# Weight sums of the down projection formed by accumulating DMAs, with the signs of four operands turned

**Trace summary.** How to read it: one execution, slowest core, us unless ns; L and a number is a source line. 1 busy time by engine, 2 the same in 40 slices (tenths; PEclk the granted TensorE clock), 3 DMA queues, 4 the chain that set the end, 5 groups by cost and what they waited for, 6 DMA issues and landing times.

```text
span 1254.3 us, 21565 instructions
## 1 busy us (share of the span) xinstructions
PE 1222.4 (97%) x8924; PEld 1211.9 (97%) x8924; DVE 882.0 (70%) x1058; ACT 454.4 (36%) x658; POOL 629.8 (50%) x380
## 2 busy tenths in 40 slices
PE   7999999999999999999999999999999899999997
PEld 7999999999999999999999999999999899999996
DVE  6795698828646545685765587775765899889645
ACT  5613311425222234543333343433343342334322
POOL 2322112121222122456666676666666988988824
PEclk9999999999999999989999999999999999999997
DMA  9269522155154454313223322132312732242203
GB/s 329 89 148 168 112 96 65 60 122 165 47 176 138 133 163 155 113 35 98 73 77 130 102 69 85 52 102 70 101 40 99 251 127 69 103 137 69 68 2 139
DMA packets 142987, 137.24 MB, mean 109 GB/s; under 512 B 10640, under 2 KB 123408, under 8 KB 142896
## 3 DMA queue, kind: packets, MB, share of 16 engines
q1 hardware_dynamic: 141744, 135.90, 35.7%
q10 hardware_dynamic: 1152, 0.06, 0.1%
HBM read 99.02 MB, written 33.65 MB: 106 GB/s over the span
## 4 chain that ended last, share of the span: by engine, by line
PE 82%; DVE 11%; issue 4%; ACT 1%; DMA 1%; POOL 1%; SPq 0%; DVEq 0%; POOLq 0%; ACTq 0%
PE psum L939 34%; PE psum L748 29%; PE psum L997 11%; PE psum L1014 2%; DVE acc L1582 2%; DVE S L1582 2%; DVE low_of L1582 1%; DVE raw_at L1582 1%; PE psum L768 1%; DVE sc_a L1582 1%; DVE sc_b L1582 1%; DMA xs<-in_x_turned 1%; PE psum L1030 1%; PE psum L860 1%; POOL w_lo L1481 1%
## 5 line engine op out<-in xcount | busy, mean ns | idle before, releaser
L1481 POOL TENSOR_TENSOR w_lo<-stage,w_hi 128x1024 fp32r<-128x1024 f32 (+1 forms) x44 | 106.5, 2422 | 385.3 <-ACT w_hi L1072 374.1
L939 PE MATMUL psum<-low_of,w_hi 128*128 128x264 f32 x1176 | 239.1, 285 | 0.0
L939 PEld LDWEIGHTS psum<-low_of,w_hi 128*128 128x128 f32 x1176 | 182.7, 188 | 0.0
L748 PE MATMUL psum<-x_hi,w_hi 128*128 128x352 f32 x720 | 155.0, 324 | 1.1 <-DVE UP L1582 0.5
L748 PE MATMUL psum<-x_hi,w_lo 128*128 128x352 f32 x720 | 154.2, 323 | 0.0
L748 PE MATMUL psum<-x_lo,w_hi 128*128 128x352 f32 x720 | 154.2, 323 | 0.0
L1582 DVE TENSOR_TENSOR acc<-psum,acc 128x528 f32<-128x528 f32 (+2 forms) x164 | 107.4, 674 | 46.1 <-PE psum L997 36.4
L939 PE MATMUL psum<-hi_a,w_hi 128*128 128x264 f32 x672 | 137.0, 285 | 0.0
L939 PE MATMUL psum<-hi_a,w_lo 128*128 128x264 f32 x672 | 135.8, 283 | 0.0
L748 PEld LDWEIGHTS psum<-x_hi,w_hi 128*128 128x128 f32 x720 | 121.5, 188 | 2.0 <-issue 1.0
L1501 POOL TENSOR_TENSOR w_lo<-pair_y,w_hi 128x512 fp32r<-128x512 f32 x55 | 86.8, 1577 | 72.6 <-ACT w_hi L1290 66.2
(11 more groups left out here) (342 smaller groups left out, 2638.2 us busy)
## 6 DMA issues: line engine op xcount, KB each, us to landing
f_scratch<-gs SPq DMA_DIRECT2D x44, 264.0 KB, 2.1
f_raw<-f_scratch SPq DMA_DIRECT2D x11, 1056.0 KB, 5.2
stage<-in_w_in SPq DMA_DIRECT2D x22, 512.0 KB, 4.8
pair_y<-in_w_ffn_gate SPq DMA_DIRECT2D x22, 512.0 KB, 5.1
stage<-in_w_ffn_up SPq DMA_DIRECT2D x22, 512.0 KB, 4.7
pair_y<-in_w_ffn_down SPq DMA_DIRECT2D x10, 512.0 KB, 4.2
stage<-in_w_ffn_down SPq DMA_DIRECT2D x10, 512.0 KB, 4.1
xs<-in_x_turned SPq DMA_DIRECT2D x8, 528.0 KB, 7.8
```

The source lines that it names most:

```text
L748: mm = pe.matmul(banks[:, b, 0:BLK], w[:, slot, col:col + P], x[:, k, b * BLK:(b + 1) * BLK], start=(i == 0 and step == 0), stop=(i == len ...
L939: mm = pe.matmul(out[:, b, :], w[:, slot, k * P:(k + 1) * P], x[:, b * HB:(b + 1) * HB], start=(first and k == 0 and step == 0), stop=(k = ...
L1481: pool.tensor_tensor(to[:, slot, 0:cols], stage[:, slot, 0:cols], hi[:, slot, 0:cols], ALU.subtract).then_inc(lo_ready, 1)
```

**Timings so far.**

| what | value |
|---|---|
| times of three runs | 1253.31, 1256.5, 1257.98 us |
| profiled execution, its own time | 1256.12 us |
| its span in the profile | 1254.3 us |
| PE (TensorE matmul) busy | 1222.4 us, 97% |
| DVE (VectorE) busy | 882.0 us, 70% |
| POOL (GpSimd) busy | 629.8 us, 50% |
| ACT (ScalarE) busy | 454.4 us, 36% |
| mean granted TensorE clock | 0.989 of full speed |

**Task.**

```python
n2 = rmsnorm(h, g_ffn)
f = silu(n2 @ w_ffn_gate) * (n2 @ w_ffn_up)     # 1056 x 2816
h = h + f @ w_ffn_down                          # 2816 x 1024
y = rmsnorm(h, g_final)
```

**Patch.** For the last eight duos, the four sums are formed by DMAs that add into their destination. SyncE loads three blocks a second time, into the buffers of `s1`, `s2` and `s3`; GpSimd issues four accumulating DMAs in SBUF (`s1 += a22`, `a21 += a11`, `s2 += s1`, `s3 += s2`) and waits for each on a semaphore before what uses it. As these DMAs only add, the weights are `a21 + a22`, `a11 + s1`, `a11 + a21` and `a12 + s2` (for the first two duos too, there still by GpSimd). The activation operands B11, B21, T3 and B22 are negated in their high and low parts, and the output quarters C11 and C12 are formed by subtraction.

The diff, cut to its core:

```diff
@@ -68,6 +68,7 @@
              + [(T3, k) for k in range(KH - 1)] + [(j, KH - 1) for j in (T1, T2, B21, T3)] + [(B22, k) for k in range(KH)]
              + [(T4, k) for k in range(KH)])
 DOWN_LOWS = (B11, B21, B22, T1, T2, T3, T4)
+NEGATED = (B11, B21, T3, B22)
 FIRST_HIGHS = (B11, B21, T1, T2, T3, T4, B22)
 FIRST_LOWS = (B11, T1, T2, T3, T4, B21, B22)
 ADD_S, ADD_5, ADD_U2, ADD_A, ADD_U3, ADD_C, ADD_B = 1, 2, 3, 4, 5, 6, 7
@@ -434,6 +435,7 @@
         y_scaled, y_stored = sem("y_scaled"), sem("y_stored")
         row_copied, y_gained, y_multiplied = sem("row_copied"), sem("y_gained"), sem("y_multiplied")
         small_out = sem("small_out")
+        sum_in, summed = [sem("sum_in0"), sem("sum_in1")], [sem(f"summed{n}") for n in range(4)]
         xt_in = [sem(f"xt_in{k}") for k in range(KD)]
 
 
@@ -654,6 +656,14 @@
                                  w_d[:, 4 * g:4 * g + 4, half * 4 * P + 2 * m * P:half * 4 * P + 2 * (m + 1) * P]
                                  ).then_inc(pair_in[st], 16)
 
+            def load_sums(d):
+
+                g, st = d // 2, duo_st(d)
+                for i, (m, h) in ((1, (1, 0)), (2, (0, 0)), (5, (0, 1))):
+                    c0 = (d % 2) * 4 * P + 2 * m * P
+                    sp.dma_start(duo_raw(d, i).rearrange("p (k n) -> p k n", k=2),
+                                 w_d[:, 4 * g + 2 * h:4 * g + 2 * h + 2, c0:c0 + 2 * P]).then_inc(sum_in[st], 16)
+
             def load_last():
 
                 for r in range(2):
@@ -713,6 +723,7 @@
                 for d in (2 * g + 2, 2 * g + 3):
                     sp.wait_ge(prod_done, duo_done(d - 2, 1, 6))
                     load_duo(d)
+                    load_sums(d)
                     if d % 2 == 0:
                         if g + 2 < GROUPS:
                             load_f(g + 2)
@@ -1295,7 +1306,10 @@
                 if i == 0:
                     act.wait_ge(pair_in[duo_st(d)], 32 * (N_GU + d // 2 + 1))
                 if i in sums:
-                    act.wait_ge(sums_ready, 4 * (N_PAIR + d) + sums[i])
+                    if d < 2:
+                        act.wait_ge(sums_ready, 4 * (N_PAIR + d) + sums[i])
+                    else:
+                        act.wait_ge(summed[sums[i] - 1], 16 * (d - 1))
                 if n < 8:
                     act.wait_ge(prod_done, 7 * N_PAIR - 3 + n // 2)
                 else:
@@ -1373,7 +1387,8 @@
                     act.wait_ge(prod_done, duo_done(2 * g - 3, 1, 6))
                 else:
                     act.wait_ge(prod_done, PB_DOWN)
-                act.activation(down_hi(g, j), down_raw(g, j), ACT.Copy).then_inc(down_hi_ready, 1)
+                act.activation(down_hi(g, j), down_raw(g, j), ACT.Copy,
+                               scale=-1.0 if j in NEGATED else 1.0).then_inc(down_hi_ready, 1)
 
             def out_tile(n):
 
@@ -1534,14 +1549,27 @@
                 pool.wait_ge(pair_in[st], 32 * (N_GU + d // 2 + 1))
                 if d == 1:
                     pool.wait_ge(f_out, 64 * N_GU)
-                pool.tensor_tensor(s1, a21, a22, ALU.add).then_inc(sums_ready, 1)
-                pool.wait_ge(sums_ready, s0 + 1)
-                pool.tensor_tensor(s2, s1, a11, ALU.subtract).then_inc(sums_ready, 1)
-                pool.tensor_tensor(a21, a11, a21, ALU.subtract).then_inc(sums_ready, 1)
-                pool.wait_ge(sums_ready, s0 + 2)
-                pool.tensor_tensor(s3, a12, s2, ALU.subtract).then_inc(sums_ready, 1)
-                pool.wait_ge(sums_ready, s0 + 4)
+                if d < 2:
+                    pool.tensor_tensor(s1, a21, a22, ALU.add).then_inc(sums_ready, 1)
+                    pool.wait_ge(sums_ready, s0 + 1)
+                    pool.tensor_tensor(s2, s1, a11, ALU.add).then_inc(sums_ready, 1)
+                    pool.tensor_tensor(a21, a11, a21, ALU.add).then_inc(sums_ready, 1)
+                    pool.wait_ge(sums_ready, s0 + 2)
+                    pool.tensor_tensor(s3, a12, s2, ALU.add).then_inc(sums_ready, 1)
+                    pool.wait_ge(sums_ready, s0 + 4)
+                else:
+                    pool.wait_ge(sum_in[st], 48 * (d // 2))
+                    pool.dma_start(s1, a22, accum_op=ALU.add).then_inc(summed[0], 16)
+                    pool.dma_start(a21, a11, accum_op=ALU.add).then_inc(summed[2], 16)
+                    pool.wait_ge(summed[0], 16 * (d - 1))
+                    pool.dma_start(s2, s1, accum_op=ALU.add).then_inc(summed[1], 16)
+                    pool.wait_ge(summed[2], 16 * (d - 1))
                 for i in range(7):
+                    if d >= 2 and i == 1:
+                        pool.wait_ge(summed[1], 16 * (d - 1))
+                        pool.dma_start(s3, s2, accum_op=ALU.add).then_inc(summed[3], 16)
+                    if d >= 2 and i == 2:
+                        pool.wait_ge(summed[3], 16 * (d - 1))
                     pool.wait_ge(piece_hi, f + i + 1)
                     raw = duo_raw(d, i)
                     pool.tensor_tensor(duo_low_at(d, i), raw, duo_hi(7 * d + i), ALU.subtract).then_inc(piece_lo, 1)
@@ -2180,7 +2208,11 @@
                     dve.wait_ge(f_ready, 3 * (N_GU - 1) + 2)
                 if j in (T1, T2, T3, T4):
                     dve.wait_ge(down_t, 4 * g + {T1: 2, T2: 4, T3: 3, T4: 4}[j])
-                tt_(down_low(g, j), down_raw(g, j), down_hi(g, j), SUB).then_inc(down_lo_ready, 1)
+                if j in NEGATED:
+                    dve.scalar_tensor_tensor(down_low(g, j), down_raw(g, j), -1.0, down_hi(g, j), MUL, SUB
+                                             ).then_inc(down_lo_ready, 1)
+                else:
+                    tt_(down_low(g, j), down_raw(g, j), down_hi(g, j), SUB).then_inc(down_lo_ready, 1)
 
             def add_out(o, q, src, products, after):
 
@@ -2188,7 +2220,7 @@
                 if after > 0:
                     dve.wait_ge(down_added, after)
                 out = b2(down_at(o, q))
-                tt_(out, couple(src), out, ADD).then_inc(down_added, 1)
+                tt_(out, out, couple(src), SUB if q in (C11, C12) else ADD).then_inc(down_added, 1)
 
             def take_out(o, work):
```

**Forecast.** TensorE sets the time, with GpSimd close behind; GpSimd's cycle of 13.2 + 8.3 = 21.5 us exceeds 20.2 us by 1.3 us, eight times, about 10 us. Forecast 1266 us, range 1252 to 1292 us.

**Outcome.** Run time went up by 1.8%.

The changed kernel took 1277.27 us (median of four runs, 1275.64 to 1279.97) against 1254.9 us for the kernel before beside it: a ratio of 1.018, 95% interval 1.0146 to 1.0214, or 22.4 us. The profiled execution took 1275.64 us, with a span of 1273.8 us, 19.5 us above the span before.

The account below looks back on a forecast made before the run.

Parts of the forecast that it names:

- Slower, by a chain of three waited transfers: In eight of ten weight groups GpSimd waits for three dependent sums in order, five low parts behind the third; slower: chance 0.57.
- an addition reads both operands and is issued by GpSimd itself, so I estimate 4.4 us: Price of each accumulating transfer, set above a 2.1 us plain 264 KB store and a 4.2 us 512 KB load.
- the 4.0 us that the prediction found affordable: Time each of three transfers may take, 11.9 us together, if GpSimd's old cycle of 20.2 us is kept.
- 8.3 us of low parts: GpSimd's five low parts behind the third transfer, 1077.00 to 1085.34 in the kernel before.
- 21.5 us for one group of weights: GpSimd's forecast cycle per group: 13.2 us of transfers plus 8.3 us of low parts, 1.3 us over the old cycle.
- The yardstick, 20.2 us: GpSimd's old cycle, from one weight group's start at 1066.46 to the next at 1086.62.
- I take nothing back: 768 KB more loads per group start sums later, eating most of GpSimd's lead over TensorE; no gain was credited for that lead.
- Signs at no cost: Turning the signs costs the same instructions, so no time was added for it.
- The way to the other side: If one accumulation lands in about 3 us, GpSimd's cycle is 17.3 us, TensorE never waits for a low part, time stays 1255 us.

**Why the prediction was half right.**

**What the change cost, and why.** The kernel became 22.4 us slower. The cause is that the accumulating DMAs ran beside loads of the same stage and were slow there. In three of the four groups with even numbers the first accumulation ran beside a 2.1 MB reload of activations and took 6.9 to 9.4 us from issue to what it released, in place of 3.5 to 4.3 us in the odd groups. The third then fell beside the next group's 1.75 MB of weights and took 7.3 to 8.0 us. In the fourth even group the reload was only 1.06 MB, the first took 5.1 us, and the third, ahead of the next load, 3.4 us. GpSimd waited for both, and TensorE waited for GpSimd: 4.6, 4.5 and 4.6 us at the third product of those three groups. With the reload alone cut to an eighth, the kernel took 1251.4 us, 0.5% under the kernel before; with the next group's loads alone held back until the third sum had landed, 1260.3 us.

**Slower, by a chain of three waited transfers: right.** The prediction put the cost in GpSimd's order, where five low parts (the weights' remainders, which TensorE multiplies) stand behind three dependent transfers. The trace shows that chain at each of the three long waits, and with GpSimd's additions back in place of the transfers, the second loads kept, the time was 1252.0 us.

**The term that was mis-sized: "an addition reads both operands and is issued by GpSimd itself, so I estimate 4.4 us".** One price for every accumulation was the step that failed. Without a load beside it one landed in 3.3 us, within the 4.0 us that the prediction found affordable; beside a load it took twice as long and more. The prediction added three such prices to 8.3 us of low parts and got 21.5 us for one group of weights; measured from the first sum of an even group to that of the next, two groups took 49.6 to 51.3 us, 24.8 to 25.7 us each. The cost was forecast as 1.3 us in each of eight groups, about 10 us; it came as three long waits. SyncE's timeline of the kernel before told when the loads run (weights, the reload, the next weights):

```profile
1061.08 0.92 SPq L653 DMA_DIRECT2D pair_y<-in_w_ffn_down  x2
1067.38 0.88 SPq L646 DMA_DIRECT2D f_raw<-f_scratch  x2
1081.52 0.92 SPq L653 DMA_DIRECT2D stage<-in_w_ffn_down  x2
```

Laid beside the new chain, it would have shown that the first accumulation overlaps the reload, and a late third the next weights; what an overlap costs, no row of the kernel before could tell.

**The yardstick, 20.2 us: wrong, and the direction in part luck.** The 1.3 us are what 21.5 us exceed the 20.2 us from the start of one even group to that of the odd one behind it. From even group to even group the kernel before took 42.3 to 44.6 us, 21.2 to 22.3 us for each, as GpSimd waited for weights in between. Against this cycle the prediction's own 21.5 us would have cost next to nothing: that the kernel became slower was forecast rightly in part by luck.

**The clock, left out.** The prediction has no term for TensorE's clock. In the group with the longest chain four matmuls took 0.65 us ahead of TensorE's waits, 1.08 us between a wait of 1.80 us and one of 4.54 us, and 1.22 us behind the second. The two levels are 2.4 and 1.2 GHz; the mean granted clock was 0.68 of full speed in the 8 us in which the third accumulation ran. The windows of the kernel before and of the changed one, 1000 to 1180 us (length, busy us and instructions of PE, PEld, DVE, ACT and POOL, then granted clock, DMA share, GB/s):

```profile
1000.00:1180.00 180.00, 174.26 (x1392) 171.71 (x1393) 157.28 (x161) 64.12 (x86) 154.30 (x92) 0.99 0.30 102
```

```profile
1000.00:1180.00 180.00, 158.32 (x1211) 156.18 (x1212) 127.27 (x142) 55.79 (x76) 100.87 (x79) 0.93 0.57 156
```

The granted clock fell from 0.99 to 0.93. PE's busy time over the kernel grew by 3.6 us for the same 8924 matmuls; with the 15.9 us more of idle time that makes the 19.5 us between the two spans.

**"I take nothing back" for the later start of the sums: right by itself, open in company.** With the second loads kept and GpSimd adding, the time did not rise. But in the changed kernel the sums of an even group started 8.7 us after its weights were issued (1066.29 to 1074.97); in the kernel before it was 5.4 us (1061.08 to 1066.46). These 3.3 us are part of what brought the third accumulation, issued 21.8 us after the weights, beside the next loads, issued 20.4 us after them. No run took them alone away. **Signs at no cost: right.** With the signs alone turned, it was 1254.8 us.

**The way to the other side.** The prediction said that TensorE would never wait for a low part if an accumulation took about 3 us, and the time would stay at 1255 us. Its condition held wherever no load ran, and with the reload cut short TensorE waited for no weight's low part and the time was 1251.4 us. That is a little below the forecast of this branch: VectorE's additions, for which TensorE had waited 4.7 us, cost it only 0.2 us in that kernel.

**How far this goes.** The run with the reload cut to an eighth also takes away the reload's traffic everywhere else, and its later products use old activations, so its gain of 0.5% is not shown for a kernel that reloads everything. That the collision is what counts rests on it together with the runs in which only the reload (1264.0 us) or only the next weights (1260.3 us) were issued later: there the same transfers became quick or slow with the loads beside them. The place of one wait was not tried either: of the seven low parts, numbered from 0, only number 5 reads the third sum, while GpSimd waits for that sum ahead of number 2, so by the code three of them could stand ahead of the wait. How much of the loss this alone would take away, no run shows. The DMA engines were busy for 0.88 and 0.92 of the time during two slow accumulations and for 0.47 during the quick one between them; whether loads slow an accumulation by sharing bandwidth or by their place in the queues was not tried. "DMA: Bandwidth & Descriptors" in the Trainium skill (Queues, rings and completion order) says that each DMA engine takes turns between the queues that have work; the 3.3 us against 7 us and more is in keeping with it, and no run here tells it from shared bandwidth.

**What to carry to other kernels.**

A DMA that takes the place of an engine's arithmetic has two prices, alone and beside the transfers of its stage, and its schedule decides which one is paid: lay the loads' issue times beside the new transfers before the change. A chain of such transfers, each waited for, passes on a delay: a late link can run into the next group's loads and be delayed again. Moving a load out of the way of one may push it onto another: with the reload held back until the third sum had landed, an odd group's third accumulation met the next weights and took 8.0 us. And a cycle that is to be the yardstick is measured from like to like, here from even group to even group.

**What the runs showed of the hardware.**

An accumulating DMA of 256 KB within SBUF, issued by GpSimd, landed in 3.3 us (median) with no load beside it, and GpSimd's own work to issue it took 0.84 to 1.2 us, whether the transfer was quick or slow: the third sum's issue in even groups took 0.89 to 0.90 us both in the changed kernel, where it landed in 7.2 us (median), and with the reload held back, where it landed in 3.3 us. So the delay is not in GpSimd's work to issue it. By the fit in "DMA: Bandwidth & Descriptors" of the Trainium skill (Anatomy of one DMA), 2.0 us and bytes over 436 GB/s, an estimate for a DMA of this size would be 2.6 us; the accumulation measured 3.3 us.

Some of VectorE's sums of two operands in SBUF became shorter in the changed kernel, in which GpSimd computed less. Rows by line, DVE, 1000 to 1200 us, of the kernel before and of the changed one (busy us, mean ns, then idle before):

```profile
L1582 DVE TENSOR_TENSOR raw_at<-f_raw 128x1056 f32<-128x1056 f32 x6 | 14.0, 2338 | 0.0
```

```profile
L1610 DVE TENSOR_TENSOR raw_at<-f_raw 128x1056 f32<-128x1056 f32 x6 | 10.1, 1686 | 0.0
```

From 2338 to 1686 ns each, while POOL's busy time in 1000 to 1180 us fell from 154.3 to 100.9 us. Part of the fall may have another source, which was not looked for: with the signs alone turned and POOL as busy as before (157.3 us), the same sums took 2089 ns. "SBUF — State Buffer" in the Trainium skill (Who interferes with whom) says that a VectorE instruction with two inputs in SBUF contends with a GpSimd instruction that reads SBUF; the trace is in keeping with it, and no run here tested it by itself.
